# Six products of the second block with the high and low input halves in one matmul of 512 columns

## The diff under test

Six products (memk, xr, yr, q, cq, w_out) pass merged=h_all: per tile one matmul of w_hi with high and low halves side by side (512 columns) and one of w_lo with the high half (256 columns, into the second half of the bank). The result is then the sum of two halves of the bank. ScalarE copies the second half to its destination, and VectorE adds the first half to it and frees the bank; for yr the GELU follows on ScalarE once that is done. For w_out VectorE adds both halves to xT, one after the other. The calls of the adds are placed between the steps of the convolution.

```diff
--- before.py
+++ after.py
@@ -199,8 +199,8 @@
     order = FIRST + SECOND
     return order[order.index(name) - 1] if name != order[0] else None
 
-LOWS1, LOWS2 = ("rg", "gu1"), ("gua", "gub")
-HALVES1, HALVES2 = ("rwo", "dn1"), ("dna", "dnb")
+LOWS1, LOWS2 = ("rg", "gu1"), ("gua", "memk", "xr", "yr", "q", "cq", "gub")
+HALVES1, HALVES2 = ("rwo", "dn1"), ("dna", "w_out", "dnb")
 
 
 def blocks_before(name, l, first, second):
@@ -1472,12 +1472,12 @@
                 n0 = norm_at(l, 0)
                 product("gua", l, scaled=scaled_before(n0), sums=("dnb", l - 1) if l else ("dn1",), merged=h_all)
                 product("dna", l, merged=hid_all, needs=lambda u, b: (hid_ok, 22 + min(2 * u + 2, 11) + l * 22))
-                product("memk", l, tok=mem, needs=lambda u, b: (h_ok, 8 * split_of_layer(l, 1)))
+                product("memk", l, tok=mem, needs=lambda u, b: (h_ok, 8 * split_of_layer(l, 1)), merged=h_all)
                 pooled_sum("dna", l)
                 wide_product("memv", l, 0, range(2, 4), [wk[:, 0], wk[:, 1]], [None, None])
-                product("xr", l, normed=8 * split_of_layer(l, 1), free=[J["memk"].taken(l, 0, b) for b in range(2)])
-                product("yr", l)
-                product("q", l)
+                product("xr", l, normed=8 * split_of_layer(l, 1), free=[J["memk"].taken(l, 0, b) for b in range(2)], merged=h_all)
+                product("yr", l, merged=h_all)
+                product("q", l, merged=h_all)
 
                 job = J["kvlru"]
                 slot_free(job, l, 0, 0)
@@ -1508,7 +1508,7 @@
                 for r in range(2):
                     mm = pe.transpose(wk[:, 3, r * P:(r + 1) * P], v_T[:, r * P:(r + 1) * P], ident[:, :])
                 mm.then_inc(vt_ok, 1)
-                product("cq", l)
+                product("cq", l, merged=h_all)
                 pe.wait_ge(acc_free, J["cq"].done(l))
                 pe.wait_ge(lru_done, 1 + l)
                 pe.wait_ge(v2_ok, 1 + l)
@@ -1539,7 +1539,7 @@
 
                 product("attn_out", l, needs=lambda u, b: (o_done, pair0 + PAIRS_WIN + (PAIRS_MEM if b else 0)))
                 product("mem_out", l, hi=h_hi[:, 4:8, :], lo=h_lo[:, 4:8, :])
-                product("w_out", l, tok=mem, needs=lambda u, b: (mg_done, 2 * u + 2 + l * 4))
+                product("w_out", l, tok=mem, needs=lambda u, b: (mg_done, 2 * u + 2 + l * 4), merged=h_all)
                 product("gub", l, scaled=scaled_before(n0 + 2), sums=("w_out", l), merged=h_all)
                 product("dnb", l, merged=hid_all, needs=lambda u, b: (hid_ok, 33 + min(2 * u + 2, 11) + l * 22))
 
@@ -1896,17 +1896,19 @@
                 act.activation(dst, dst, ACT.Silu).then_inc(rg_ok, 1)
 
             def memk(l, it, b):
-                act.copy(km[:, 2 * b:2 * b + 2, :], acc[:, b, :, 0:S]).then_inc(acc_free, 1)
+                act.copy(km[:, 2 * b:2 * b + 2, :], acc[:, b, :, S:2 * S]).then_inc(low_ok, 1)
 
             def memv(l, it, b):
                 act.copy(vm[:, b, :], wk[:, b]).then_inc(acc_free, 1)
 
             def xr(l, it, b):
-                act.copy(XR[:, bass.ts(it, 4), 4:4 + S][:, 2 * b:2 * b + 2, :], acc[:, b, :, 0:S]).then_inc(acc_free, 1)
+                act.copy(XR[:, bass.ts(it, 4), 4:4 + S][:, 2 * b:2 * b + 2, :], acc[:, b, :, S:2 * S]).then_inc(low_ok, 1)
 
             def yr(l, it, b):
-                act.activation(gy[:, bass.ts(it, 4), :][:, 2 * b:2 * b + 2, :], acc[:, b, :, 0:S], ACT.Gelu_apprx_tanh)\
-                    .then_inc(acc_free, 1)
+                y = gy[:, bass.ts(it, 4), :][:, 2 * b:2 * b + 2, :]
+                act.copy(y, acc[:, b, :, S:2 * S]).then_inc(low_ok, 1)
+                act.wait_ge(acc_free, J["yr"].taken(l, it, b))
+                act.activation(y, y, ACT.Gelu_apprx_tanh)
 
             def gates_e(l, it, b):
                 for cb in range(2):
@@ -1932,10 +1934,10 @@
                     ins.then_inc(acc_free, 1)
 
             def q_e(l, it, b):
-                act.copy(q_2[:, 2 * b:2 * b + 2, :], acc[:, b, :, 0:S]).then_inc(acc_free, 1)
+                act.copy(q_2[:, 2 * b:2 * b + 2, :], acc[:, b, :, S:2 * S]).then_inc(low_ok, 1)
 
             def cq_e(l, it, b):
-                act.copy(cq_2[:, 2 * b:2 * b + 2, :], acc[:, b, :, 0:S]).then_inc(acc_free, 1)
+                act.copy(cq_2[:, 2 * b:2 * b + 2, :], acc[:, b, :, S:2 * S]).then_inc(low_ok, 1)
 
             def mem_out(l, it, b):
 
@@ -2838,8 +2840,9 @@
                 head("memk", l, "dna", into_mix)
 
                 dve.memset(w_diag[:].bitcast(F32), 0.0).then_inc(zero_ok, 1)
-                rest("memk", None, l)
-                head("memv", l, "memk", None)
+                memk = add_high("memk", lambda it, b: km[:, 2 * b:2 * b + 2, :])
+                rest("memk", memk, l)
+                head("memv", l, "memk", memk)
 
                 def memv_xr(c):
                     if c == 1:
@@ -2868,28 +2871,41 @@
 
                 step("xr", l, 0, 3)
                 dve.memset(XR[:, :, 0:4], 0.0).then_inc(pad_ok, 1)
-                for p in range(3):
-                    step("xr", l, 1, p)
+                xr = add_high("xr", lambda it, b: XR[:, 4 * it + 2 * b:4 * it + 2 * b + 2, 4:4 + S])
+                yr = add_high("yr", lambda it, b: gy[:, 4 * it + 2 * b:4 * it + 2 * b + 2, :])
+                step("xr", l, 1, 0)
+                xr(l, 0, 0)
+                step("xr", l, 1, 1)
+                step("xr", l, 1, 2)
+                xr(l, 0, 1)
                 dve.wait_ge(pad_ok, 1 + l)
                 conv(0, 0)
                 step("xr", l, 1, 3)
                 conv(0, 1)
                 step("yr", l, 0, 0)
+                xr(l, 1, 0)
                 conv(0, 2)
                 step("yr", l, 0, 1)
                 conv(0, 3)
                 step("yr", l, 0, 2)
+                xr(l, 1, 1)
                 step("yr", l, 0, 3)
                 conv_low(0)
                 conv(1, 0)
-                for p in range(3):
-                    step("yr", l, 1, p)
-                    conv(1, p + 1)
+                step("yr", l, 1, 0)
+                yr(l, 0, 0)
+                conv(1, 1)
+                step("yr", l, 1, 1)
+                conv(1, 2)
+                step("yr", l, 1, 2)
+                yr(l, 0, 1)
+                conv(1, 3)
                 step("yr", l, 1, 3)
-                head("q", l, "yr", None)
+                head("q", l, "yr", yr)
                 conv_low(1)
-                rest("q", None, l)
-                head("kvlru", l, "q", None)
+                query = add_high("q", lambda it, b: q_2[:, 2 * b:2 * b + 2, :])
+                rest("q", query, l)
+                head("kvlru", l, "q", query)
                 rest("kvlru", None, l)
                 head("gates", l, "kvlru", None)
 
@@ -2915,8 +2931,9 @@
                 head("cq", l, "gates", None)
                 dve.wait_ge(vt_ok, 1 + l)
                 dve.tensor_copy(v_2[:].rearrange("p r n -> p (r n)"), wk[:, 3, 0:S]).then_inc(v2_ok, 1)
-                rest("cq", None, l)
-                head("lru_out", l, "cq", None)
+                memory_query = add_high("cq", lambda it, b: cq_2[:, 2 * b:2 * b + 2, :])
+                rest("cq", memory_query, l)
+                head("lru_out", l, "cq", memory_query)
 
                 def recurrence_out(i):
 
@@ -2937,7 +2954,7 @@
                 head("mem_out", l, "attn_out", branch(0))
                 rest("mem_out", branch(2), l)
                 head("w_out", l, "mem_out", branch(2))
-                into_b = residual2(1.0, 2, n0 + 2, gain_of(l, FFN2_N))
+                into_b = residual2_merged("w_out", 1.0, 2, n0 + 2, gain_of(l, FFN2_N))
                 rest("w_out", into_b, l, [lambda: None] * J["w_out"].iters)
                 head("gub", l, "w_out", into_b)
                 deviation(n0 + 2)
```

## What the kernel has to compute

```python
x = x + 0.5 * swiglu_2(rmsnorm(x, ffn1_norm[l]), ffn1_w_gate[l], ffn1_w_up[l], ffn1_w_down[l])
h = rmsnorm(x, mix_norm[l])
proj = h @ w_in[l]                       # q, k, v, xr, yr, cq, g are columns of it
q, xr, yr, cq = ...                      # 512, 1024, 1024 and 512 columns
g = sigmoid(proj[..., o6:] + gate_bias[l])
br_attn = window_attention(q, k, v, attn_sinks[l]) @ w_attn_out[l]
br_lru = rglru_branch(xr, yr, conv_w[l], conv_b[l], ...) @ w_lru_out[l]   # scan(conv(xr)) * gelu(yr)
br_mem = memory_attention(cq, rmsnorm(mem, mem_norm[l]), w_mem_kv[l]) @ w_mem_out[l]  # memory keys: 512 columns
merged = g[:, :, 0] * br_attn + g[:, :, 1] * br_lru + g[:, :, 2] * br_mem
x = x + merged @ w_out[l]
x = x + 0.5 * swiglu_2(rmsnorm(x, ffn2_norm[l]), ffn2_w_gate[l], ffn2_w_up[l], ffn2_w_down[l])
```

## Where the time went without the edit

| what | value |
|---|---|
| time, median of 3 (lowest to highest) | 2451.97 us (2446.45 to 2452.46) |
| profiled execution, its time and its span | 2450.87 us, span 2448.7 us |
| granted TensorE clock, mean | 0.994 |
| PE busy | 2390.4 us (98%), 14650 matmuls |
| PEld busy | 2060.7 us (84%) |
| DVE busy | 1504.1 us (61%) |
| ACT busy | 1210.0 us (49%) |
| DMA | 398.29 MB, mean 163 GB/s |
| chain that ended last | PE 88%, DVE 4%, issue 3%, ACT 2%, POOL 2% |
| DVE adds a half from acc to 128x512 (L2465) | 691 ns each |
| ACT copies a half of 128x512 from acc (L1861) | 587 ns each |

### Its profile

The page is one execution under the profiler, slowest core; times in us unless marked ns, Lnnn a source line. Parts: engine busy times, 40 slices in busy tenths (PEclk is TensorE's granted clock), DMA queues, the critical chain, the costliest instruction groups (busy, mean ns, idle before and its releaser), DMA issues.

```text
span 2448.7 us, 40506 instructions
## 1 busy us (share of the span) xinstructions
PE 2390.4 (98%) x14650; PEld 2060.7 (84%) x14650; DVE 1504.1 (61%) x2244; ACT 1210.0 (49%) x1776; POOL 145.6 (6%) x121
## 2 busy tenths in 40 slices
PE   7999999999899998999999999999999999999999
PEld 6755788888788867888888999898888899989887
DVE  5377533322553466766876748777677766677874
ACT  4366422222343434554554576555555545865553
POOL 3000000000000001000000012100000000221000
PEclk9999999999999999999999999999999999999999
DMA  9486633332243414656656655356566565544654
GB/s 324 151 270 203 212 102 95 94 99 95 82 129 95 146 63 136 201 164 193 198 175 194 189 161 175 127 172 190 176 193 187 177 194 163 176 134 149 202 168 150
DMA packets 397629, 398.29 MB, mean 163 GB/s; under 512 B 17344, under 2 KB 394720, under 8 KB 397520
## 3 DMA queue, kind: packets, MB, share of 16 engines
q1 hardware_dynamic: 394656, 390.25, 51.7%
q0 software_dynamic: 2864, 6.58, 0.8%
HBM read 395.73 MB, written 1.05 MB: 162 GB/s over the span
## 4 chain that ended last, share of the span: by engine, by line
PE 88%; DVE 4%; issue 3%; ACT 2%; POOL 2%; DMA 0%; SPq 0%; ACTq 0%; DVEq 0%; POOLq 0%
PE acc L1015 27%; PE acc L1026 25%; PE acc L1019 21%; PE wk L1090 2%; PE acc L1090 2%; PE wk L1198 2%; PE acc L1109 1%; PE acc L1531 1%; DVE w_lo L2191 1%; PE acc L1234 1%; ACT w_hi L1579 1%; PE wk L1234 1%; PE wk L1216 1%; POOL bias L945 1%; PE wk L1109 1%
## 5 line engine op out<-in xcount | busy, mean ns | idle before, releaser
L2191 DVE TENSOR_TENSOR w_lo<-raw,w_hi 128x1024 fp32r<-128x1024 f32 (+1 forms) x656 | 816.6, 1258 | 561.1 <-ACT w_hi L1579 559.4
L1579 ACT CAST w_hi<-raw 128x1024 fp32r<-128x1024 f32 (+1 forms) x650 | 664.0, 1034 | 479.7 <-PE acc L1026 372.7
L1026 PE MATMUL acc<-h_all,w_lo 128*128 128x256 f32 (+1 forms) x3696 | 574.8, 298 | 0.0
L1019 PE MATMUL acc<-h_all,w_hi 128*128 128x256 f32 (+1 forms) x3360 | 554.9, 318 | 10.4 <-DVE rot L2507 4.2
L1026 PEld LDWEIGHTS acc<-h_all,w_lo 128*128 128x128 f32 x3696 | 524.7, 191 | 40.4
L1019 PEld LDWEIGHTS acc<-h_all,w_hi 128*128 128x128 f32 x3360 | 486.4, 191 | 55.1 <-issue 12.8
L1015 PE MATMUL acc<-h_all,w_hi 128*128 128x512 f32 x2016 | 507.5, 394 | 4.8 <-DVE h_all L2315 4.5
L1015 PEld LDWEIGHTS acc<-h_all,w_hi 128*128 128x128 f32 x2016 | 363.4, 189 | 71.2 <-issue 5.0
L1015 PE MATMUL acc<-hid_all,w_hi 128*128 128x512 f32 x880 | 221.5, 392 | 0.0
L1015 PEld LDWEIGHTS acc<-hid_all,w_hi 128*128 128x128 f32 x880 | 156.8, 188 | 26.8
L1026 PEld LDWEIGHTS acc<-hid_all,w_lo 128*128 128x128 f32 x1056 | 152.6, 188 | 17.1
(11 more groups left out here) (402 smaller groups left out, 2176.2 us busy)
## 6 DMA issues: line engine op xcount, KB each, us to landing
raw<-in_w_in_dram SPq DMA_DIRECT2D x100, 512.0 KB, 4.2
raw<-in_ffn_w_in_dram SPq DMA_DIRECT2D x88, 512.0 KB, 3.6
raw<-in_ffn_w_gate_dram SPq DMA_DIRECT2D x88, 512.0 KB, 4.2
raw<-in_ffn_w_up_dram SPq DMA_DIRECT2D x88, 512.0 KB, 4.3
raw<-in_ffn_w_down_dram SPq DMA_DIRECT2D x80, 512.0 KB, 4.0
ring<-in_ada_w_dram SPq DMA_DIRECT2D x58, 512.0 KB, 6.1
raw<-in_ret_w_qkvg_dram SPq DMA_DIRECT2D x48, 512.0 KB, 3.6
raw<-in_ffn_w_out_dram SPq DMA_DIRECT2D x40, 512.0 KB, 3.4
```

The lines of the kernel that those rows point to most:

```text
L1019: pe.matmul(outs[cb], w_hi[:, s, k, c], x[:, kk, t], start=(u == 0 and k == 0 and x is hi), stop=False, skip_group_check=True)
L1026: mm = pe.matmul(o, w_lo[:, s, k, cb * P:(cb + 1) * P], x[:, u * KCH + k, t], start=False, stop=(last and k == nk - 1), skip_group_check=True)
L1579: act.copy(w_hi[:, s, 0:nk, :], raw[:, s, 0:nk, :]).then_inc(hi_done, 1)
L2191: dve.tensor_tensor(w_lo[:, s, 0:nk, :], raw[:, s, 0:nk, :], w_hi[:, s, 0:nk, :], ALU.subtract).then_inc(lo_done, 1)
```

## Timing with the edit

Change in run time: +0.62%.

The changed kernel takes 2465.1 us (median of 6 runs, 2461.07 to 2468.87) against 2449.92 us (2446.45 to 2452.46) of the kernel before: 15.2 us more, ratio 1.0062 with a 95% interval of 1.0052 to 1.0072. Forecast were 2449 us and a range up to 2456 us.

The account below looks back on a forecast made before the run. TensorE, busy 98% of the span, was taken to set the end. Terms -6.5 + 3.0 + 1.2 + 0.5 = -1.8 us, put at -3 us for a perhaps shorter step: 2449 us, range 2442 to 2456 us.

Parts of the forecast that it names:

- The gain: All six products: a weight unit takes 2.79 us in place of 2.88, 0.09 us less, so 6.5 us over 72 units.
- the 0.5 us allowed for that stretch: Stretch of the convolution, where VectorE has most to do: part of one addition shows, +0.5 us.
- the strongest way to a slower kernel: Convolution stretch: additions queue on VectorE, weight casts come late, TensorE stalls 2 to 3 us a product; 2461 us, slower 0.12.
- The wait at the end of q: End of the queries: TensorE, already waiting 0.7 us, waits about 0.75 us more; +3.0 us over four ends with cq.
- that at the end of cq: End of the memory queries: the same 0.75 us more for copy and addition, within the same +3.0 us.
- The term for the sum of squares: Behind the mixing output: the second addition moves the sum's start by about 0.6 us a layer, +1.2 us.
- inside a product the second bank covers this: Within each product: the bank freed only after copy and 0.69 us addition costs nothing, as the second bank covers it.

## Looking back

### Why the prediction was wrong

The forecast was no measurable change (-3 us); measured were +15.2 us. The main cause: the addition that the split result needs on VectorE makes TensorE wait 2.8 us for the last block of the memory queries and 3.2 us for the sum of squares behind the mixing output, in each layer, and behind these waits TensorE runs on at 1.2 in place of 2.4 GHz for a while. With these two products put back and the other four merged, the kernel takes 2446.89 us, 3.1 us less than the kernel before.

- **The gain was right.** The prediction took 0.09 us a weight unit (2.88 to 2.79 us), 6.5 us in all, since narrow matmuls already follow each other without gaps. The profile of the changed kernel shows 2.79 us, also while the convolution fills VectorE; the 0.5 us allowed for that stretch did not show, nor did what the forecast named as the strongest way to a slower kernel (additions queueing behind the convolution, with TensorE stalled 2 to 3 us in every product there). The kernel is slower by another way.
- **The wait at the end of q was right, that at the end of cq was not.** The prediction had TensorE wait about 0.75 us more at the end of either query product, for copy and addition. That held for the queries q (from 0.7 to 1.5 us). At the memory queries cq it was 2.1 us more (from 0.7 to 2.8 us). The step took VectorE as free when the block is ready. It was not: two splits of 6.79 us beside GpSimd had put it back, and two more stood ahead of the addition. With the addition moved ahead of one split the wait was 1.7 us and the kernel 7.0 us faster.
- **The term for the sum of squares was mis-sized.** The prediction moved it by the second addition once, 0.6 us a layer; it measured 3.2 us. Its step "inside a product the second bank covers this" failed: the bank was free in time, but the addition lies in a ring through ScalarE (cast) and VectorE (split) that took 5.54 of the 5.76 us of a block. With 0.69 us more a block the ring took 6.2 to 7.0 us and TensorE 5.58 us, so the ring is the slower one, and the lag adds up over four blocks. In the kernel before, with that one operation added and all matmuls left narrow, the sum waited 2.15 us and the time was 4.7 us longer.
- **The clock was missing from the sum.** The prediction put nothing for it. Behind the waits of 2.8 and 3.2 us TensorE ran at half clock: six matmuls of the sum took 2.90 us in place of 1.53 us. With the same waits filled with idle matmuls the kernel took 2455.32 us, so 9.8 us of the loss are the clock. The Trainium skill, page "TensorE: Matmul & The Clock Gate", section "HAM oscillation — how this bites in real kernels", describes a kernel that starts at the slower clock again after each of its waits; the trace agrees for the four waits of 2.8 and 3.2 us, with granted clocks of 0.93 to 0.97 in the stretches that hold them against 1.00 in the kernel before, and the two waits of 1.5 us behind the queries were not followed by a lower clock.

The parts add up as waits +12.2 (2 x 3.2 behind the mixing output, 2 x 2.1 at cq, 2 x 0.8 at q), clock +9.8, gain -6.5, together 15.5 us against 15.2 us measured.

One thing has to be told apart from this: the stretch ahead of the six products, which is the same in all kernels, took between 1337.93 and 1343.07 us in the profiles, with granted clocks from 0.93 to 1.00 between 100 and 150 us. So times of single runs differ by up to 5 us for a reason that has nothing to do with the change. The profiles can be read without it, from VectorE's memset of w_diag at the start of the six products in the first layer to the last matmuls (L1550, L1558 with the waits filled):

| kernel | memset at, us | from there to the last matmuls, us | against the kernel before, us |
|---|---|---|---|
| before | 1342.60 | 1100.32 | |
| changed | 1340.63 | 1116.07 | +15.8 |
| changed, mixing output put back | 1341.88 | 1105.78 | +5.5 |
| changed, memory queries put back | 1338.29 | 1107.30 | +7.0 |
| changed, both put back | 1340.86 | 1098.40 | -1.9 |
| changed, waits filled with idle matmuls | 1343.07 | 1106.56 | +6.2 |
| changed, last addition of cq one split earlier | 1342.96 | 1109.93 | +9.6 |
| before, one VectorE operation a block added in the mixing output | 1337.93 | 1104.35 | +4.0 |

By this table too the parts hold: 15.8 us lost, of which 9.5 us (1116.07 less 1106.56) go when the waits are filled. With the memory queries alone put back the kernel gained 8.8 us, and not the 11.9 us of the medians; 7.9 us had been expected of it, and half clock behind the mixing output of the first layer was some 1.6 us shorter in it than in the changed kernel. The gain of the four products that stay merged is 1.9 us here and 3.1 us by the medians, so it is shown in sign and hardly in size.

### What to carry to other kernels

When the work that frees a result moves to another engine, look at the order of that engine's queue where the next stage waits for the last block, and compare one turn of the dependence ring with the time of a block: slack of 0.2 us is none, and a lag grows from block to block. Averages (VectorE 61% busy) show neither. A stall of TensorE has to be priced with the half clock behind it, here 9.8 us on top of 12.2 us; if a wait of that size can't be avoided, idle matmuls in it can be worth their trouble: here they took 9.8 us off. And before a difference of a few us between two runs is explained, the stretch ahead of the change has to be compared: here it alone moved by up to 5 us.

### What the runs showed of the hardware that was not expected

- The waits of 1.5 us (end of q), 1.7 us (cq with the addition moved) and 2.15 us (the squares in the kernel before with one addition more) were followed by full clock in these profiles, those of 2.8 and 3.2 us by half clock. So 1.1 us of wait taken away at cq in each layer was worth 7.0 us (6.1 us by the profiles, read from the start of the six products). For 2.15 us this rests on one profile, of the fastest of ten runs.
- Going from 256 to 512 columns a matmul saves 0.09 us for eight tiles, 11 ns a tile: here fp32r matmuls of 256 columns lost almost nothing to their number, with weights loaded in between (24 loads in 2.88 us against 16 in 2.79 us).
- Pairs of VectorE splits took 2.36 us alone, 3.17 us and 6.79 us beside GpSimd operations.
- The granted clock of the same code differs from run to run: between 100 and 150 us it was 0.93 in the kernel before, 0.97 in the changed kernel and 1.00 with the memory queries put back.
